# Half products whose moving high and low parts are streamed as one 512-column product

**Trace summary.** How to read it: one execution, slowest core, us unless ns; L and a number is a source line. 1 busy time by engine, 2 the same in 40 slices (tenths; PEclk the granted TensorE clock), 3 DMA queues, 4 the chain that set the end, 5 groups by cost and what they waited for, 6 DMA issues and landing times.

```text
span 2778.1 us, 44773 instructions
## 1 busy us (share of the span) xinstructions
PE 2711.0 (98%) x16462; PEld 2368.3 (85%) x16462; DVE 1830.8 (66%) x2556; ACT 1066.6 (38%) x1428; POOL 102.3 (4%) x190
## 2 busy tenths in 40 slices
PE   5999999999999999999989999999999999999998
PEld 4788888888788888878778999999999998888886
DVE  7856666666665666445676888888888883334334
ACT  4344444445422222232242444444444443223223
POOL 0030000000000000012200000000000000000000
PEclk9999999999999999999999999999999999999999
DMA  9942222222377777646733444443434436522222
GB/s 362 322 122 84 84 85 84 85 84 77 98 214 218 218 214 218 180 151 207 232 129 114 134 120 119 109 129 106 132 106 125 109 91 219 204 96 93 98 98 106
DMA packets 454247, 401.16 MB, mean 144 GB/s; under 512 B 21595, under 2 KB 378226, under 8 KB 451456
## 3 DMA queue, kind: packets, MB, share of 16 engines
q1 hardware_dynamic: 430064, 340.83, 41.0%
q0 software_dynamic: 14176, 54.69, 5.5%
q10 hardware_dynamic: 9904, 4.26, 0.6%
HBM read 378.73 MB, written 20.99 MB: 144 GB/s over the span
## 4 chain that ended last, share of the span: by engine, by line
PE 93%; DVE 3%; issue 1%; DMA 1%; ACT 1%; SPq 1%; DVEq 0%; POOL 0%; ACTq 0%
PE acc_bank L632 19%; PE acc_bank L634 19%; PE acc_bank L633 19%; PE two_banks L632 3%; PE two_banks L634 3%; PE two_banks L633 3%; PE bank_pb L634 2%; PE bank_pb L632 2%; PE bank_pb L633 2%; PE bank_ta L632 2%; PE bank_tb L632 2%; PE bank_tb L634 2%; PE bank_ta L634 2%; PE bank_tb L633 2%; PE bank_ta L633 2%
## 5 line engine op out<-in xcount | busy, mean ns | idle before, releaser
L608 DVE TENSOR_TENSOR w_lo<-raw,w_hi 128x1024 fp32r<-128x1024 f32 x305 | 373.2, 1224 | 694.2 <-ACT w_hi L602 694.2
L602 ACT CAST w_hi<-raw 128x1024 fp32r<-128x1024 f32 x305 | 320.2, 1050 | 885.7 <-PE acc_bank L634 424.0
L632 PE MATMUL acc_bank<-h_hi,w_hi 128*128 128x512 f32 x1268 | 503.5, 397 | 6.4 <-DVE h_lo L1633 6.4
L634 PE MATMUL acc_bank<-h_hi,w_lo 128*128 128x512 f32 x1268 | 494.9, 390 | 0.0
L633 PE MATMUL acc_bank<-h_lo,w_hi 128*128 128x512 f32 x1268 | 494.5, 390 | 0.0
L632 PEld LDWEIGHTS acc_bank<-h_hi,w_hi 128*128 128x128 f32 x1268 | 238.5, 188 | 55.9 <-issue 6.5
L634 PEld LDWEIGHTS acc_bank<-h_hi,w_lo 128*128 128x128 f32 x1268 | 238.4, 188 | 50.9
L633 PEld LDWEIGHTS acc_bank<-h_lo,w_hi 128*128 128x128 f32 x1268 | 238.7, 188 | 47.3
L632 PE MATMUL acc_bank<-h_hi,s_hi 128*128 128x256 f32 x608 | 172.1, 283 | 0.0
L633 PE MATMUL acc_bank<-h_lo,s_hi 128*128 128x256 f32 x608 | 172.1, 283 | 0.0
L634 PE MATMUL acc_bank<-h_hi,s_lo 128*128 128x256 f32 x608 | 172.1, 283 | 0.0
(11 more groups left out here) (531 smaller groups left out, 6484.6 us busy)
## 6 DMA issues: line engine op xcount, KB each, us to landing
raw<-in_w_in_dram SPq DMA_DIRECT2D x148, 512.0 KB, 4.0
raw<-in_w_mod_dram SPq DMA_DIRECT2D x96, 512.0 KB, 4.5
raw<-in_w_ffn_up_dram SPq DMA_DIRECT2D x96, 512.0 KB, 4.4
raw<-in_w_ffn_down_dram SPq DMA_DIRECT2D x86, 512.0 KB, 3.6
raw_odd<-in_w_ffn_up_dram SPq DMA_DIRECT2D x76, 512.0 KB, 4.5
mods_low<-in_w_mod_dram SPq DMA_DIRECT2D x32, 512.0 KB, 9.8
raw<-in_w_out_dram SPq DMA_DIRECT2D x32, 512.0 KB, 4.2
y<-in_w_mod_dram POOLq DMA_DIRECT2D x64, 256.0 KB, 4.4
```

Source lines behind the costliest of these rows:

```text
L602: act.copy(w_pair(g, gp)[0][:], raw[n % RAW][:]).then_inc(hi_ready, 1)
L608: dve.tensor_tensor(w_l[:], raw[n % RAW][:], w_h[:].bitcast(F32), ALU.subtract).then_inc(lo_ready, 1)
L632: pe.matmul(o, stat[0], mov[0], start=start, stop=False)
L634: return pe.matmul(o, stat[1], mov[0], start=False, stop=stop)
```

**Starting point.**

| | before |
|---|---|
| median of 3 runs | 2779.85 us |
| profiled execution, its time / its span | 2779.62 / 2778.1 us |
| busy PE / PEld | 2711.0 (98%) / 2368.3 us (85%) |
| busy DVE / ACT / POOL | 1830.8 (66%) / 1066.6 (38%) / 102.3 us (4%) |
| chain that ended last: PE / DVE | 93% / 3% |
| moved by DMA | 401.16 MB, mean 144 GB/s |
| first and last 256-column product into bank_ta (second piece of a block) | 1535.8 and 2284.3 us |

**Reference program.**

```python
def conv_ffn(h, w_up, conv_w, conv_b, w_down):        # h: 512 x 2048, w_up: 2048 x 11008
    u = h @ w_up
    a, b = jnp.split(u, 2, axis=-1)
    a_pad = jnp.pad(a, ((0, 0), (CONV_WIDTH - 1, 0), (0, 0)))
    a = lax.conv_general_dilated(a_pad, conv_w[:, None, :], window_strides=(1,), padding='VALID',
                                 dimension_numbers=('NWC', 'WIO', 'NWC'),
                                 feature_group_count=D_FF) + conv_b
    return (jax.nn.gelu(a, approximate=True) * b) @ w_down
```

**Modification.** The high and low parts of the moving halves lie side by side (`h_both`, `t1` to `t3`), and one product with the high weights streams both: the high part into the first half of a bank, the low part into the second. The low weights' product of 256 columns goes into the first half. Each result is then in two halves of its bank that have to be added: VectorE's `c_sum` has 14 events for 7, and two banks (of products 0 and 1) are first copied by ScalarE. Weight sum 1 (X21 + X22) is a second load of X21 into `sums` and a transfer from GpSimd's queue that adds X22; weight sum 3 (X11 + X21) is such a transfer too. VectorE keeps weight sums 2 and 4. GELU of a block moves to a place in the next block's list.

```diff
-            [("h_hi", [P, KT, T], F32R), ("h_lo", [P, KT, T], F32R)],
+            [("h_both", [P, 2, KT, T], F32R)],
...
+SUM_ORDER = ("ma", "ca", "0a", "0b", "2a", "1a", "2b", "3a", "3b", "5a", "4a", "5b", "6a", "6b")
...
-        CUT_BANKS = [b[:, 0:H] for b in (SC0, TA, TB, PB, A[2], A[0], A[1])]
+        CUT_FULL = [SC0, TA[:], TB[:], PB[:], A[2][:], A[0][:], A[1][:]]
+        CUT_BANKS, CUT_LOW = [b[:, 0:H] for b in CUT_FULL], [b[:, H:T] for b in CUT_FULL]
...
+            def cut_load_s1(s, it):
+                sp.dma_start(w_sums[:, 0, :].rearrange("p (k n) -> p k n", k=8), cut_cols(s, it, 0, 1)).then_inc(s1_landed, 16)
...
             with sp.Fori(0, CUT // 2 - 1) as it:
                 for s in range(2):
+                    sp.wait_ge(lo_ready, cut_piece(s, 1) + 1 + it * 14)
+                    cut_load_s1(s + 1, it)
...
-                        mm = three(CUT_BANKS[p], (wh[:, k, :], wl[:, k, :]), (mh[:, k, :], ml[:, k, :]), k == 0, k == 7)
+                        both = CUT_FULL[p].rearrange("p (h t) -> p h t", h=2)
+                        if k < 7:
+                            pe.matmul(both, wh[:, k, :], mov[:, :, k, :], start=k == 0, stop=False)
+                        mm = pe.matmul(CUT_BANKS[p], wl[:, k, :], mov[:, 0, k, :], start=False, stop=False)
+                        if k == 7:
+                            mm = pe.matmul(both, wh[:, k, :], mov[:, :, k, :], start=False, stop=True)
...
+            def keep_c22(s, it):
+                act.wait_ge(multiplied, cut_piece(s, 1) + 1 + it * 14)
+                act.wait_ge(act_ready, WHOLE + s + it * 2)
+                act.copy(c22, CUT_BANKS[1]).then_inc(mid_out, 1)
...
-                if n == 1:
-                    cut_landed(dve, s, it, X21)
-                    cut_landed(dve, s, it, X22)
-                    TTe(w_sums[:, 0, :], cut_raw(s, X21), cut_raw(s, X22), ALU.add).then_inc(sums_ready, 1)
...
-                elif n == 3:
-                    TTe(cut_raw(s, X21), cut_raw(s, X11), cut_raw(s, X21), ALU.add).then_inc(sums_ready, 1)
...
+            def c_sum(s, it, event):
+                if event in ("ma", "ca"):
+                    kept, p = ((m1, 0), (c22, 1))[event == "ca"]
+                    dve.wait_ge(mid_out, 2 * s + p + 1 + it * 4)
+                    TTe(kept, CUT_LOW[p], kept, ALU.add).then_inc(halves, 1)
+                    return
...
+                if low:
+                    dve.wait_ge(halves, SUMS * s + SUM_ORDER.index(event[0] + "a") + 1 + it * (2 * SUMS))
+                    TTe(dst, CUT_LOW[p], dst, ALU.add).then_inc(halves, 1)
+                    return
...
+            def s1_sum(s, it=0):
+                pool.wait_ge(s1_landed, 16 * (s + 1) + it * 32)
+                cut_landed(pool, s, it, X22)
+                pool_turn(2 * s + 1, it)
+                pool.dma_start(w_sums[:, 0, :], cut_raw(s, X22), accum_op=ALU.add).then_inc(s1_ready, 16)
+
+            def s3_sum(s, it=0):
+                cut_landed(pool, s, it, X11)
+                cut_landed(pool, s, it, X21)
+                pool_turn(2 * s, it)
+                pool.dma_start(cut_raw(s, X21), cut_raw(s, X11), accum_op=ALU.add).then_inc(s3_ready[s % 2], 16)
...
             with pool.Fori(0, (ACT_HOME - WHOLE) // 2) as it:
                 for s in range(2):
+                    s3_sum(s + 2, it)
                     spill(WHOLE + s, it)
+                    s1_sum(s + 2, it)
```

More of the change, by code:

```diff
@@ L83 @@
 H = T // 2
+MERGED = tuple(range(7))
+SUM_ORDER = ("ma", "ca", "0a", "0b", "2a", "1a", "2b", "3a", "3b", "5a", "4a", "5b", "6a", "6b")
+SUMS = len(SUM_ORDER)
+SUMS_DONE = [max(k + 1 for k, e in enumerate(SUM_ORDER) if e[0] == str(n)) for n in range(7)]
+SUMS_DONE += [1, 2]
 ACT_HOME = FB - 3
@@ L145, in block_kernel @@
              ("h_lo_first", [P, 12, T], F32), ("mods_lo", [P, 2, 2, T], F32)])
-        h_hi, h_lo = RH[0]["h_hi"], RH[0]["h_lo"]
+        h_both = RH[0]["h_both"]
+        h_hi, h_lo = h_both[:, 0], h_both[:, 1]
         x_again, gain1 = RH[1]["x_again"], RH[1]["gain1"]
@@ L168, in block_kernel @@
             [("kv_kept", [P, 12, 256], F32), ("start_hi", [P, 2, PIECE], F32R), ("start_lo", [P, 2, PIECE], F32R)],
-            [(f"t{n}_{part}", [P, 8, H], F32R) for n in (1, 2, 3) for part in ("hi", "lo")]
+            [(f"t{n}", [P, 2, 8, H], F32R) for n in (1, 2, 3)]
             + [(f"y{n}", [P, 8, H], F32) for n in (21, 11, 12, 22)],
@@ L288, in block_kernel @@
         t_step = sem("t_step")
+        s1_landed, s1_ready, s3_ready = sem("s1_landed"), sem("s1_ready"), [sem(f"s3_ready{i}") for i in range(2)]
         sums_ready, mid_out, halves = sem("sums_ready"), sem("mid_out"), sem("halves")
@@ L402, in cut_moving @@
         def cut_moving(p):
[L404 to L407, removed]
+            t = [RO[8][f"t{n}"][:] for n in (1, 2, 3)]
+            return (h_both[:, :, 0:8, 0:H], t[0], t[1], h_both[:, :, 8:16, 0:H], t[2], h_both[:, :, 8:16, H:T],
+                    h_both[:, :, 0:8, H:T])[p]
         def ring_slot(b):
@@ L572, in _ @@
                 cut_load(0, 0, q)
+            sp.wait_ge(h_ready, KT + 3)
+            cut_load_s1(0, 0)
             sp.wait_ge(h_ready, KT + 4)
@@ L580, in _ @@
                         cut_load(s + 2, it, q)
+            sp.wait_ge(lo_ready, cut_piece(CUT - 2, 1) + 1)
+            cut_load_s1(CUT - 1, 0)
             for q, p in ((X11, 4), (X21, 4), (X12, 5), (X22, 6)):
@@ L1039, in up_cut @@
                         if p == 0:
-                            pe.wait_ge(mid_out, s + it * 2)
+                            pe.wait_ge(halves, SUMS * (s - 1) + SUMS_DONE[7] + it * (2 * SUMS))
                         else:
-                            pe.wait_ge(halves, 7 * (s - 1) + (5, 1, 3, 4, 6, 7)[p - 1] + it * 14)
+                            pe.wait_ge(halves, SUMS * (s - 1) + SUMS_DONE[(8, 0, 2, 3, 5, 6)[p - 1]] + it * (2 * SUMS))
                     else:
@@ L1050, in up_cut @@
                     wh, wl = piece(S_HI[S_PAIR[p]], 8), piece(S_LO[S_PAIR[p]], 8)
-                    mh, ml = cut_moving(p)
+                    mov = cut_moving(p)
                     for k in range(8):
-                        mm = three(CUT_BANKS[p], (wh[:, k, :], wl[:, k, :]), (mh[:, k, :], ml[:, k, :]), k == 0, k == 7)
+                        if p not in MERGED:
+                            mm = three(CUT_BANKS[p], (wh[:, k, :], wl[:, k, :]), (mov[:, 0, k, :], mov[:, 1, k, :]), k == 0, k == 7)
+                            continue
+                        both = CUT_FULL[p].rearrange("p (h t) -> p h t", h=2)
[4 more added lines that the diff above has]
+                            mm = pe.matmul(both, wh[:, k, :], mov[:, :, k, :], start=False, stop=True)
                     mm.then_inc(multiplied, 1)
@@ L1074, in down @@
                             elif b == 4:
-                                pe.wait_ge(halves, 7 * CUT - 1)
+                                pe.wait_ge(halves, SUMS * (CUT - 1) + SUMS_DONE[5])
                             elif b == 1:
-                                pe.wait_ge(halves, 7 * CUT)
+                                pe.wait_ge(halves, SUMS * CUT)
                         else:
@@ L1443, in _ @@
                     if it == 3 and k < 3:
-                        half_hi(k + 1, RO[8][("t1_hi", "t3_hi", "t2_hi")[k]][:])
+                        half_hi(k + 1, RO[8][("t1", "t3", "t2")[k]][:, 0])
             def cut_hi(s, it, p):
@@ L1451, in cut_hi @@
                 else:
-                    act.wait_ge(sums_ready, 4 * s + {1: 1, 2: 2, 4: 3, 5: 4}[p] + it * 8)
+                    if p == 1:
+                        act.wait_ge(s1_ready, 16 * (s + 1) + it * 32)
+                    elif p == 4:
+                        act.wait_ge(s3_ready[s % 2], 16 * (s // 2 + 1) + it * 16)
+                    else:
+                        act.wait_ge(sums_ready, 2 * s + {2: 1, 5: 2}[p] + it * 4)
                 g0 = cut_piece(s, 0)
@@ L1465, in keep_m1 @@
                 if s or not isinstance(it, int):
-                    act.wait_ge(halves, 7 * (s - 1) + 3 + it * 14)
+                    act.wait_ge(halves, SUMS * (s - 1) + SUMS_DONE[2] + it * (2 * SUMS))
                 else:
@@ L1469, in keep_m1 @@
                 act.copy(m1, CUT_BANKS[0]).then_inc(mid_out, 1)
+            def keep_c22(s, it):
+                act.wait_ge(multiplied, cut_piece(s, 1) + 1 + it * 14)
+                act.wait_ge(act_ready, WHOLE + s + it * 2)
+                act.copy(c22, CUT_BANKS[1]).then_inc(mid_out, 1)
             def first_tap(s, it):
-                act.wait_ge(halves, 7 * s + 6 + it * 14)
+                act.wait_ge(halves, SUMS * s + SUMS_DONE[5] + it * (2 * SUMS))
                 j = slice(WHOLE + s, WHOLE + s + 1) if isinstance(it, int) else ds(it * 2 + (WHOLE + s), 1)
@@ L1481, in gelu_cut, with up_cut @@
                 A_(gelu_out[:], small[:, 0, :], ACT.Gelu_apprx_tanh).then_inc(gelu_ready, 1)
-            def up_cut(s, it=0, final=False):
+            def up_cut(s, it=0, first=False, final=False):
```

(104 more changed lines are left out.)

**Outcome.** New time over old: 0.9966, so close to no change.

The changed kernel takes 2772.24 us (median of 8 executions, 2769.64 to 2773.19) where the kernel before takes 2780.11 us (8 executions, 2779.67 to 2781.9): ratio 0.9966, 95% interval 0.9958 to 0.9975. It is faster by 7.9 us; 28 us were forecast. The profiled execution took 2772.21 us, its span is 2770.7 us.

A forecast was written before the change was run, and what follows sets the result against it. TensorE was taken to set the pace in the cut blocks; each step of k falls from 0.36 to 0.3467 us, giving back 28.4 us over 38 blocks, nearly all kept: 2752 us, range 2747 to 2768 us.

The forecast's parts named there:

- TensorE sets the pace: In the stretch of the cut blocks TensorE is busy in all of 100 us, VectorE in 87.73, ScalarE in 43.99.
- The price of a step of k, one product start fewer: In the cut blocks each step saves a fixed 0.0133 us, 0.36 becoming 0.3467 us; 38 blocks give back 28.4 us.
- VectorE's list, with two weight sums fewer and seven small sums more, fits into a block: Per cut block VectorE loses 2.3 us and gains 2.9, reaching about 18.3 of 19.41 us: tight but fits.
- The strongest case for slower: VectorE's list, also waiting for casts and late adding transfers, sets the block at about 20.5 us; kernel about 2793; slower 0.09.
- The adding transfers: In the cut blocks, even twice a plain 512 KB load's 4.6 us fits the 14 us or so from load to use.
- The DMA share: In the cut blocks the fifth weight load per block and two adds raise it from 0.43 to perhaps 0.7.

**Why the prediction was right in direction and wrong in size.**

The prediction was 2752 us (2747 to 2768) with TensorE keeping nearly all of 28.4 us; measured are 2772.24 us, 7.9 us less than before. The main cause: where one 512-column and one 256-column product take the place of three of 256, a step takes 0.3525 us and not the forecast 0.3467 (before, 0.36). So 16.0 us are saved, and a stop of TensorE at the start of the cut blocks takes 5.2 of them back.

- **TensorE sets the pace, before and after: right.** It is busy in 100 of 100 us in both kernels, and in the steady part it never waits.
- **The price of a step of k, one product start fewer: mis-sized, and the main cause of the small gain.** The prediction took the distances of uniform streams, 0.2267 us for 512 columns and 0.12 us for 256, and added them: 0.3467 us for a step of k instead of 0.36. In the changed kernel the widths alternate, and a step takes 0.3525 us. Over 38 x 56 steps 16.0 us are saved and not 28.4, so this term alone loses 12.4 us. It is the change of width that costs it. With seven wide products, then the eight narrow ones, then the last wide one the kernel took 2764.67 us; with all products made 512 wide every distance was 226.7 ns; with the moving columns laid out in one run nothing changed; and with three narrow products under the same DMA traffic every distance was 120.0 ns. The two prices had been read correctly, but each held only among its like.
- **VectorE's list, with two weight sums fewer and seven small sums more, fits into a block: right, but its size was not.** 18.3 of 19.41 us were forecast; it is busy 85.77 of 100 us, 16.9 of 19.74 us a block, which is less than before (17.7) and not more. The durations do add up to more (from 1600 to 2200 us 18.9 us a block, before 18.6), but neighbouring operations overlap by 1.8 us where they overlapped by 0.9. The strongest case for slower, VectorE's list setting the block at 20.5 us, didn't occur.
- **The adding transfers: right in the steady part, missed at the start.** One takes 7.0 us to landing, within the doubled 4.6 us that the prediction allowed, and ScalarE's wait for it (about 3 us per block) never reaches TensorE. But the argument counted on about 14 us from the load of the sum's first term to its use, in every block. At the first block there were 10.8: the second load of X21, which starts the sum X21 + X22, was issued at 1526.8 us behind four other loads, and TensorE was ready for the product at 1537.6 us. The sum was there at 1537 us and the low part of its weights, after VectorE's list, at 1541.5 us. So TensorE stopped for 3.94 us where it had stopped for 0.4 us; the eight steps behind the stop took 1.65 us more, as the granted clock averaged 0.66 from 1541 to 1546 us. That is 5.2 us. With sum 1 of the first two blocks put back on VectorE the stop is 0.4 us again, the clock stays at 1.00, and the kernel took 2765.82 us. With that load merely issued ahead of the four others it took 2770.37 us, as the second block then had a stop of 2.5 us.
- **The DMA share: 0.81, not 0.7.** In the steady part it cost nothing but slower loads.

The sum over the profiles: 28.4 - 12.4 - 5.2 = 10.8 us; the spans differ by 7.4 us. Of the 3.4 us between, about 0.6 is a short wait at the start of the down projection, 0.8 is not accounted for, and 2.0 was there ahead of the cut blocks: the first product after the gap at 1412 us begins 1.97 us later in the profile after. The kernels do the same work up to there, and the executions of the kernel before spread by 2.2 us among themselves; whether that part belongs to the change was not tested. In the traces of the changed kernel and its six variants this product begins 1.0 to 2.8 us later than in the one trace of the kernel before, and the shift is there before 105 us of the span, so it doesn't come from the work of the cut blocks. With three 256-column products a step again, but with all that came along with the wide one, the kernel takes 2788.28 us, 7 us more than the 2781.14 of before: the wide product gives about 15 us, and the rest of the change takes back about 7, most of it at the start of the cut blocks.

The Trainium skill, page "TensorE: Matmul & The Clock Gate", section "Back-to-back issue gap", gives for an isolated product of N columns N / 2.4 + 2.5 ns, by which the estimates are 215.8 ns at 512 and 109.2 ns at 256 columns. It says that in a stream the spacing is set by the weight load and the product together, and gives about 131 ns at 512 columns there. This case's trace has 226.7 and 120.0 ns in uniform streams with a weight load each, more than either figure, so the measurement decides on the size. That the two operations set the spacing together is not shown: no run here separates the weight load from the product.

**What to carry to other kernels.**

A distance between product starts that was read from a uniform stream is the price in a uniform stream. Where a change makes wide and narrow products alternate, expect to lose part of what the saved start is worth (here 5.8 of 13.3 ns per step), and put products of one width behind each other where the accumulation allows it. When a sum moves from an engine to a longer chain of load and transfer, check the first pass by itself: the lead that hides the chain in the loop isn't there yet. Here the stop of 3.94 us also brought a stretch of half clock with it (0.66 over the next 5 us), while one of 2.5 us in a variant did not (1.00). The kernel with both repairs, products grouped by width and the first two sums left on VectorE, was not run.

**What the runs showed of the hardware.**

- After 256-column products, the distances behind 512-column ones are 233.3, 235.8, 228.3, 232.5, 230.8 ns and from the sixth on 226.7; after 512-column ones, the first 256-column one takes 113.3 ns and the others 119.2 and 120.0. In strict alternation the wide ones average 235.4 and the narrow ones 117 ns. The pattern repeats in every product to about a nanosecond when grouped. What inside TensorE or its queue does this was not looked into; no run separates the weight loads from the products.
- Two runs of 256 moving columns, 8 or 32 KB apart, stream as fast as one run of 512: in alternation with 256-column products 235.4 ns in either layout, and 226.7 ns in a stream of 512-column products alone, as in the whole blocks.
- The clock: behind TensorE's stop of 3.94 us it was granted at 0.66 over the next 5 us, its lower level of 1.2 GHz for part of them; behind a stop of 2.5 us in a variant it stayed at 1.00.
- TensorE's distances of 120.0 ns between 256-column products are the same at a DMA share of 0.43 and of 0.80.
- A 512 KB adding transfer within SBUF from GpSimd's queue takes 4.6 us to landing at the quiet start of the stage and 7.0 us in its middle, up to 8.4 us beside the first blocks' loads. The 512 KB weight loads beside it go from 4.5 us before to 7.4 and 7.7 us. That such transfers are tied to GpSimd's queue is stated by the Trainium skill, page "DMA: Bandwidth & Descriptors", section "SWDGE vs HWDGE vs iDMA"; all of them stand on that queue here.
